# Two of four weight sums moved from GpSimd to VectorE, and SwiGLU columns and operand sums moved within the rounds

### What is the reference?

```python
def swiglu(h, w_in, w_out):
    gu = h @ w_in
    gate, up = gu[..., :D_FF], gu[..., D_FF:]
    return (jax.nn.silu(gate) * up) @ w_out
...
        h = h + 0.5 * swiglu(rmsnorm(h, ffn1_norm[l]), ffn1_w_in[l], ffn1_w_out[l])
...
        h = h + 0.5 * swiglu(rmsnorm(h, ffn2_norm[l]), ffn2_w_in[l], ffn2_w_out[l])
```

### What was edited?

The first two sums of each group of four become one VectorE instruction, ahead of the splits of chunks 2 and 5; GpSimd makes the third and fourth after it. The split of the SwiGLU columns of the round behind moves from chunk 4 to chunk 5 of a wide round; in the first stage of each network, both narrow rounds' columns are split there too, in place of one at the end of the narrow round and one in chunk 3. The operand sums of that first stage move from the end of narrow round 1 into its chunks 4 to 7.

```diff
--- before.py
+++ after.py
@@ -354,12 +354,8 @@
 
         def hidden_behind(s, k, u, peeled, behind):
 
-            if s.kind == "ffn_in" and k >= behind and s.rounds[-1][1] is None and k == 4:
-                return None
-            if s.kind == "ffn_in" and k == 5 and behind == 2:
-                return None
-            if s.kind == "ffn_in" and not (peeled and k < behind):
-                return s, k - behind, (u - behind) % 2
+            if s.kind == "ffn_in":
+                return (s, 4, 0) if k == 5 and behind == 1 else None
             if s.kind == "ffn_out" and peeled and k < behind:
                 return s.hid_of, s.hid_of.n - behind + k, (s.hid_of.n - behind + k) % 2
             return None
@@ -1386,15 +1382,9 @@
             def weight_sums(s, wide, c):
 
                 q = seven_number(s, wide, SEVEN.index(c))
+                a_ = 2 * c % CH
                 if q:
-                    pool.wait_ge(t13_used, q)
                     pool.wait_ge(t24_used, q)
-                a_ = 2 * c % CH
-                for n in range(2):
-                    pool.wait_ge(landed[a_ + n], (s.r0 + 2 * wide + 2 * c // CH) * 32 + 32)
-                b12 = raw[:, a_ + 1, 1, :]
-                pool.tensor_tensor(w_sums[:, 0, :], raw[:, a_, 0, :], b12, ALU.add)
-                pool.tensor_tensor(w_sums[:, 1, :], raw[:, a_ + 1, 0, :], b12, ALU.add).then_inc(t13_sum, 1)
                 pool.wait_ge(t13_sum, q + 1)
                 pool.tensor_tensor(w_sums[:, 2, :], w_sums[:, 1, :], raw[:, a_, 0, :], ALU.add).then_inc(sem("t2_sum"), 1)
                 pool.wait_ge(sem("t2_sum"), q + 1)
@@ -1841,15 +1831,16 @@
                     if c in SEVEN:
                         weight_sums_hi(s, wide, SEVEN.index(c))
                     if c == 3:
-                        if s.name[-3:] == "in0" and wide == 1:
-                            hidden_hi(s, 1, 1)
                         if s.kind == "ffn_out" and wide == 0:
                             operand_sums_hi(s, 1)
                         if s.kind == "ffn_in" and wide == 3:
                             operand_sums_hi(after(s, 2 * wide)[0], 0)
-                    if c == 4:
+                    if c == 5:
                         for s_, k_ in halves_behind(s, wide):
                             hidden_hi(s_, k_, k_ % 2)
+                        if s.name[-3:] == "in0" and wide == 1:
+                            for k_ in range(2):
+                                hidden_hi(s, k_, k_)
 
             def placed(s, k, t):
 
@@ -1921,6 +1912,8 @@
                             ple_out(s, 1)
                         if s is s0 and peeled and k == 0 and c == CH - 1:
                             x_squares(0)
+                        if s.name[-3:] == "in0" and k == 1 and c >= 6:
+                            operand_sums_hi(s, c - 6)
                         if peeled:
                             beside_act(act, s.name, k, c - 4)
                     for b in batches_of(s, k, peeled):
@@ -1938,9 +1931,6 @@
                         if s.name == "a_out":
                             act.wait_ge(sem("norm_columns_in"), 16)
                     second_half(k, u)
-                    if s.name[-3:] == "in0" and k == 1:
-                        for i in range(2):
-                            operand_sums_hi(s, i)
                     following = after(s, k)
                     if following and following[2] is not None:
                         begin_wide(following[0], following[2], (s, k, None))
@@ -2162,6 +2152,17 @@
                 dve.tensor_tensor(wlo[:, i % SPLIT, 0:n, :], raw[:, i % CH, 0:n, :], whi[:, i % SPLIT, 0:n, :].bitcast(F32),
                                   ALU.subtract).then_inc(lo_done, 1)
 
+            def weight_sums(s, wide, c):
+
+                q = seven_number(s, wide, SEVEN.index(c))
+                if q:
+                    dve.wait_ge(t13_used, q)
+                a_ = 2 * c % CH
+                for n in range(2):
+                    dve.wait_ge(landed[a_ + n], (s.r0 + 2 * wide + 2 * c // CH) * 32 + 32)
+                b12 = raw[:, a_ + 1, 1, :].unsqueeze(1).to_broadcast([P, 2, NB])
+                dve.tensor_tensor(w_sums[:, 0:2, :], raw[:, a_:a_ + 2, 0, :], b12, ALU.add).then_inc(t13_sum, 1)
+
             def weight_sums_lo(s, wide, c):
 
                 q = seven_number(s, wide, SEVEN.index(c))
@@ -2251,6 +2252,8 @@
 
                 before = ahead_of(s, 2 * wide)
                 for c in range(2, CH):
+                    if c in SEVEN:
+                        weight_sums(s, wide, c)
                     wide_lo(s, wide, 2 * c)
                     if c == CH - 1:
                         combine_products(s, wide)
@@ -2260,8 +2263,6 @@
                     if c == 2 and before[2] is not None:
                         finish_wide(before[0], before[2])
                     if c == 3:
-                        if s.name[-3:] == "in0" and wide == 1:
-                            hidden_lo(s, 1, 1)
                         if s.kind == "ffn_out" and wide == 0:
                             operand_sums(s, 1)
                         if s.kind == "ffn_in" and wide == 3:
@@ -2271,8 +2272,12 @@
                             operand_sums_lo(s, 1)
                         if s.kind == "ffn_in" and wide == 3:
                             operand_sums_lo(after(s, 2 * wide)[0], 0)
+                    if c == 5:
                         for s_, k_ in halves_behind(s, wide):
                             hidden_lo(s_, k_, k_ % 2)
+                        if s.name[-3:] == "in0" and wide == 1:
+                            for k_ in range(2):
+                                hidden_lo(s, k_, k_)
 
             PLE, GATES = ("ple0", "ple1"), ("gate0", "gate1")
 
@@ -2354,6 +2359,11 @@
                             split_lo(s, k, c, 1 if s.kind == "ple" or s.tiles == 12 else 2)
                         for b in s.mid.get(c - 2, []) if peeled and k == 0 and s.kind != "ple" else []:
                             operand_lo(s, b, u)
+                        if s.name[-3:] == "in0" and k == 1 and c < 6:
+                            operand_sums(s, c - 4)
+                        if s.name[-3:] == "in0" and k == 1 and c == CH - 1:
+                            for i in range(2):
+                                operand_sums_lo(s, i)
                         if s.kind == "gate" and k and c in (5, 6):
                             scale_or_shift(s, k, c - 5)
                         if s.kind == "ple" and c == 7:
@@ -2367,11 +2377,6 @@
                     made = hidden_behind(s, k, u, peeled, 1)
                     if made:
                         hidden_lo(*made)
-                    if s.name[-3:] == "in0" and k == 1:
-                        for i in range(2):
-                            operand_sums(s, i)
-                        for i in range(2):
-                            operand_sums_lo(s, i)
                     following = after(s, k)
                     if following and following[2] is not None:
                         begin_wide(following[0], following[2], (s, k, None))
```

### What does the profiler show before the change?

The page is one execution under the profiler, slowest core; times in us unless marked ns, Lnnn a source line. Parts: engine busy times, 40 slices in busy tenths (PEclk is TensorE's granted clock), DMA queues, the critical chain, the costliest instruction groups (busy, mean ns, idle before and its releaser), DMA issues.

```text
span 2715.0 us, 32827 instructions
## 1 busy us (share of the span) xinstructions
PE 2671.9 (98%) x12038; PEld 2196.8 (81%) x12038; DVE 1887.4 (70%) x2308; ACT 1388.4 (51%) x1836; POOL 403.5 (15%) x272
## 2 busy tenths in 40 slices
PE   8999999999999999999999999999999999999999
PEld 6787878788888788777887788887888888888887
DVE  6688868776644466778768886667556586567566
ACT  5454444545544455454445544455555364575463
POOL 1222323330000000223423230020000000021000
PEclk9999999999999999999999999999999999999999
DMA  8666566668754467566666657765457576546754
GB/s 280 208 217 209 187 222 206 213 197 261 252 167 153 146 201 226 186 225 210 203 212 221 213 189 244 224 216 164 148 174 250 165 219 227 180 146 200 239 180 137
DMA packets 348577, 550.91 MB, mean 203 GB/s; under 512 B 40992, under 2 KB 120096, under 8 KB 347648
## 3 DMA queue, kind: packets, MB, share of 16 engines
q1 hardware_dynamic: 346624, 539.90, 62.4%
q0 software_dynamic: 1648, 8.86, 1.0%
q10 hardware_dynamic: 144, 0.04, 0.0%
HBM read 525.59 MB, written 23.07 MB: 202 GB/s over the span
## 4 chain that ended last, share of the span: by engine, by line
PE 85%; DVE 5%; DMA 4%; SPq 3%; ACT 2%; issue 1%; ACTq 0%; DVEq 0%
PE bank L1504 17%; PE bank L1506 17%; PE bank L1505 17%; PE bank L1571 10%; PE bank L1573 10%; PE bank L1572 10%; DMA hidf<-hidden_squares 3%; DVE wlo L2162 2%; SPq L1356 1%; SPq L1274 1%; ACT whi L1793 1%; DVE hid L2230 1%; DVE w_sums_lo L2172 1%; DVE hidq L2235 1%; PE bank L1463 1%
## 5 line engine op out<-in xcount | busy, mean ns | idle before, releaser
L2002 DVE TENSOR_TENSOR wlo<-raw,whi 128x1024 fp32r<-128x1024 f32 (+3 forms) x559 | 642.2, 1158 | 540.8 <-ACT whi L1653 535.8
L1653 ACT CAST whi<-raw 128x1024 fp32r<-128x1024 f32 (+3 forms) x559 | 550.0, 992 | 647.9 <-PE bank L1506 622.5
L2162 DVE TENSOR_TENSOR wlo<-raw,whi 128x1024 fp32r<-128x1024 f32 (+1 forms) x416 | 535.3, 1322 | 114.8 <-ACT whi L1793 112.2
L1793 ACT CAST whi<-raw 128x1024 fp32r<-128x1024 f32 (+1 forms) x416 | 407.5, 998 | 356.8 <-PE bank L1573 356.8
L1504 PE MATMUL bank<-whi,p_hi 128*128 128x512 f32 x1184 | 465.5, 393 | 3.3 <-DVE wlo L2002 3.3
L1506 PE MATMUL bank<-whi,p_lo 128*128 128x512 f32 x1184 | 461.3, 390 | 0.0
L1505 PE MATMUL bank<-wlo,p_hi 128*128 128x512 f32 x1184 | 461.1, 389 | 0.0
L1504 PE MATMUL bank<-whi,q_hi 128*128 128x512 f32 x864 | 340.7, 394 | 0.5 <-DVE wlo L2002 0.5
L1506 PE MATMUL bank<-whi,q_lo 128*128 128x512 f32 x864 | 336.8, 390 | 0.0
L1505 PE MATMUL bank<-wlo,q_hi 128*128 128x512 f32 x864 | 336.6, 390 | 0.0
L1571 PE MATMUL bank<-whi,p_hi 128*128 128x512 f32 x676 | 266.6, 394 | 17.3 <-DVE wlo L2162 17.3
(11 more groups left out here) (382 smaller groups left out, 3296.2 us busy)
## 6 DMA issues: line engine op xcount, KB each, us to landing
raw<-in_ffn_w_in_dram SPq DMA_DIRECT2D x704, 256.0 KB, 3.6
raw<-in_ffn_w_out_dram SPq DMA_DIRECT2D x320, 256.0 KB, 3.8
raw<-in_w_in_a_dram SPq DMA_DIRECT2D x192, 256.0 KB, 3.1
raw<-in_w_in_mix_dram SPq DMA_DIRECT2D x128, 256.0 KB, 3.2
raw<-in_w_ple_gate_dram SPq DMA_DIRECT2D x128, 256.0 KB, 3.7
raw<-in_w_in_b_dram SPq DMA_DIRECT2D x128, 256.0 KB, 3.1
raw<-in_w_out_mix_dram SPq DMA_DIRECT2D x64, 256.0 KB, 3.2
raw<-in_w_o_a_dram SPq DMA_DIRECT2D x64, 256.0 KB, 3.8
```

The lines of the kernel that those rows point to most:

```text
L1653: act.copy(whi[:, c % SPLIT, 0:n, 0:w], raw[:, c, 0:n, 0:w]).then_inc(hi_done, 1)
L1793: act.copy(whi[:, i % SPLIT, 0:n, :], raw[:, i % CH, 0:n, :]).then_inc(hi_done, 1)
L2002: dve.tensor_tensor(wlo[:, c % SPLIT, 0:n, 0:w], raw[:, c, 0:n, 0:w], whi[:, c % SPLIT, 0:n, 0:w].bitcast(F32), ALU.subtract).then_inc(lo_ ...
L2162: dve.tensor_tensor(wlo[:, i % SPLIT, 0:n, :], raw[:, i % CH, 0:n, :], whi[:, i % SPLIT, 0:n, :].bitcast(F32), ALU.subtract).then_inc(lo_d ...
```

### What were the times without the change?

| | us |
|---|---|
| median of 3 runs | 2718.07 (2710.43 to 2722.16) |
| the profiled execution | 2716.71, span 2715.0 |
| TensorE busy (PE) | 2671.9 (98%) |
| VectorE busy (DVE) | 1887.4 (70%) |
| ScalarE busy (ACT) | 1388.4 (51%) |
| GpSimd busy (POOL) | 403.5 (15%) |

### Did it help?

Faster: a run takes 1.3% less time than it did.

The changed kernel takes 2681.23 us (median of 4 runs, 2680.76 to 2682.02) against 2715.74 us for the kernel before on the same chip (4 runs, 2710.43 to 2722.16). The ratio is 0.9872, with a 95% interval from 0.9849 to 0.9895: 34.5 us, or 1.3%, faster. The forecast was 2697 us, 21 us faster.

What follows compares the result with a forecast made beforehand. The prediction took TensorE, busy 98% of the span, to bound the kernel. From 2718 us it took off 24 us of waits and added 3 us for the sums, giving 2697 us, range 2681 to 2716 us.

Steps and rivals of the forecast that it cites:

- 3 us lost by the sums: Two sums per VectorE instruction, 52 times; ScalarE waits a microsecond or so for the last sum, mostly hidden; 3 us lost.
- The main mechanism: Splitting SwiGLU columns one chunk later and spreading first-stage operand sums removes TensorE's waits for weights' low parts; 24 us won.
- 24 of the 31.3 us: TensorE's 18 waits for a weight tile's low part in wide SwiGLU rounds total 31.3 us; 24 us counted as won.
- the 7.0 us wait: TensorE's longest low-part wait, before the first network's first wide round, blamed on operand sums in a row on VectorE; 7.0 us.
- the late sum: Last weight sum, after GpSimd's two additions of 1.76 us or so each, comes about 5 us after VectorE reaches the chunk.
- The relief for VectorE: Two of four GpSimd additions, which slow VectorE's splits to 1.40 us, go; no separate gain was given.
- The strongest way to the other side: Last sum delays ScalarE before the next split in all 26 wide rounds, about 1.2 us each, 31 us: 2725 us.

### Why the prediction had the side right and the size too small

The forecast was 2697 us from 2718: 24 us of TensorE's waits won, 3 us lost by the sums. The kernel came to 2681.2 us, 34.5 us below the 2715.7 us measured beside it, at the low end of the range of 2681 to 2716 us, and the gain is 1.6 times the 21 us forecast. The main mechanism was right, and both terms of the sum were too small. The step that failed is "24 of the 31.3 us" as the worth of the new order: with the sums left on GpSimd it was worth 43.1 us. The cost of the sums, taken as 3 us, was 9.8 us. The two errors pulled against each other, so the total came nearer than its larger term, and that is luck.

**The main cause, right.** The gain comes from two moves in the order of the work. With the SwiGLU columns split one chunk later and nothing else changed, the kernel took 2686.7 us, 27.7 us less than before: ScalarE no longer stands still for a transfer while weights wait behind it. With only the first stage of each network changed, the operand sums above all, it took 2700.0 us, 14.5 us less. With both and the weight sums left on GpSimd it took 2671.4 us, 43.1 us less, about the sum of the two (42.2). That the operand sums and not the narrow rounds' columns made the 7.0 us wait was said rightly too: spreading only them left one wait of 0.7 us there, and the kernel was 0.6 us from the one with those columns moved as well.

**What was won was sized too small.** The prediction took 24 of the 31.3 us of waits and nothing else. Two things were left out. First, all of the 31.3 us were to be had: with the sums on GpSimd no wait of TensorE for a low part is left in the wide rounds, and TensorE's idle time falls from 43.1 to 11.2 us. Second, waits can cost more than they last. Before, TensorE ran at a granted clock of 0.50 in the 5 us in which the 7.0 us wait ended and at 0.72 in the next 5 us; behind the 3.9 us wait of the second network, and behind two short ones of 1.9 and 2.0 us, it fell to 0.50 as well. Behind two others, of 2.0 and 2.7 us, it stayed at 1.00, so the length of a wait alone did not tell which it would be. Weighing the busy time of each such stretch by what its clock lacked gives 8.1 us over the feed-forward stages (2.96 x 0.50 + 5.00 x 0.28 = 2.9 us for the first wait), and none in the changed kernel, whose mean clock is 1.000 against 0.995. That is most of the 11.3 us by which TensorE's busy time fell. The Trainium skill, page "TensorE: Matmul & The Clock Gate", section "What's actually happening", has the engine's clock fall to the lower of two levels after idleness and return after sustained work, and the trace agrees with that for the 7.0 us wait: 0.50 behind it, 1.00 from 70 us. The windows of the kernel before showed this loss, and so did its mean clock of 0.995. The starts of the multiplications account for the rest. They come 227 ns apart at a granted clock of 1.00 and 427 ns apart at 0.50, and the last one ahead of a stop still counts as busy for 389 ns, so each stop hides up to 0.16 us. Added up over the trace by these distances, which take the clock's share from the multiplications themselves and not from windows, the 11.3 us are 7.9 us of clock and 3.4 us of such tails. Moving the columns alone took 10.4 us off TensorE's busy time: 3.5 us of clock and 6.9 us of tails.

**What the sums cost was sized too small as well, by three times.** The prediction gave them 3 us; they cost 9.8 us (2681.2 with them, 2671.4 without). It had the mechanism: the last sum comes about 5 us after VectorE gets to the chunk (4.9 us in the chain, 1.15 + 2.15 + 1.63), and ScalarE waits for it. But ScalarE's wait for it, taken as a microsecond or so and mostly hidden, was 77.2 us in 43 waits, 1.8 us each. In eight of the 26 wide rounds it reached TensorE, which waited 0.7 or 0.8 us there (6.0 us in all) and had none of these waits with the sums on GpSimd. In the chain of each of the eight, the split of the columns, now in the same chunk 5, follows the late sum. A second effect was left out: VectorE's own split of the first two sums now mostly meets GpSimd's additions and takes 2.06 us in place of 1.22. How much each of the two costs stays open. That it is these and not VectorE's additional work was shown by putting the third and fourth sum on VectorE as well: it gets 72 us more of additions, and the kernel gets faster, 2668.9 us.

**The relief for VectorE was real and worth nothing.** The prediction counted it as a credit that GpSimd would slow the splits less. They fell from 1.40 to 1.24 us. But with the slower ones (1.43 us) and the order changed, TensorE did not wait for them at all in the wide rounds. A faster engine pays only where the next one waits for it.

**The strongest way to the other side** was that the late sum costs 1.2 us in each of the 26 wide rounds, 31 us. The sums cost a third of that, 9.8 us, with the columns one chunk later, as the late sum is on TensorE's path in eight rounds and not in 26. With the columns where they were it costs more than twice that: the sums on VectorE alone took the kernel to 2781.1 us, 66.6 us slower. There VectorE's sum for chunk 5 stands behind the split of the columns, and so behind their transfer (6.64 us of ScalarE's time in one round), and GpSimd and ScalarE behind the sum. So the parts of this change don't add up: the move of the sums is only bearable because the columns left chunk 4.

### What carries over to other kernels?

An operation that waits for a transfer holds up all that stands behind it in its engine's order; ask for each such wait how much of the engine's lead it eats, and put it one step later before making anything faster. When work moves from an idle helper engine onto a busy one, the price is less the added busy time than the moment at which its result comes and the waits that it now stands behind; if a chain of small dependent operations must move, ask what moving all of it would give. Here the third and fourth sum took 2.15 and 1.63 us on GpSimd and 0.7 us each on VectorE, and the gaps between the engines were 0.13 us or less: all four sums on VectorE (2668.9 us) or all four on GpSimd (2671.4 us) were both better than two and two (2681.2 us). And count a stop of TensorE with the slow stretch that may follow it: look at the granted clock in the windows after each wait before summing up what removing it is worth.

### What did the runs show of the hardware?

- Two stops of TensorE of only 1.9 and 2.0 us were each followed by a 2 us stretch at a granted clock of 0.50 or 0.52 in the kernel before, while after two others of 2.0 and 2.7 us, and after the waits of 0.8 us and less in the changed kernel, it stayed at 1.00. With only the first two sums moved to VectorE, it stayed at 1.00 even after one of 3.5 us.
- GpSimd and VectorE hold each other up. A VectorE addition of 128x128 takes 0.29 us and took 1.23 to 1.40 us beside GpSimd's additions; the one that started at 57.48 us ended at 58.71 us, 0.15 us after the GpSimd addition that had started ahead of it. The split of 128x512 takes 0.69 us with GpSimd silent and 1.35 us in the changed kernel; GpSimd's own addition of 128x512 took between 1.3 and 2.3 us. The Trainium skill, page "SBUF — State Buffer", section "SBUF: two separate sides", states that the two share a port pair which one instruction gets whole while the other stands still, also where VectorE has two inputs in SBUF; the rows agree.
- The same addition of 128x512 takes 0.69 us on VectorE (the third and fourth sums moved there) and 1.7 to 2.0 us on GpSimd.

The same addition of 128x128 in the kernel before, where three of the four instructions met GpSimd's additions, and in the kernel with the columns later and the operand sums spread, where none did (count | busy us, mean ns | idle before):

```profile
L2184 DVE TENSOR_TENSOR x_sums<-x_sums,parts_out 128x128 f32<-128x128 f32 x4 | 4.2, 1044 | 0.1
```

```profile
L2183 DVE TENSOR_TENSOR x_sums<-x_sums,parts_out 128x128 f32<-128x128 f32 x4 | 1.2, 292 | 0.1
```
